# Attention and mixture-of-experts layer: a gather of its own for the last batch, the last batch pipelined and scattered by quarters, stores on two queues

### What is the reference?

```python
h2 = rms_norm(x, ffn_norm_g)                     # 256 tokens x 1024
x = x + hierarchical_moe(h2, ...)
# in it, for each expert e with its tokens xb:
a = xb @ w_gate[e]                               # 1024 x 256
u = xb @ w_up[e]                                 # 1024 x 256
y = (silu(a) * u) @ w_down[e]                    # 256 x 1024
# each row times its weight, added into its token's row
```

### What does the change do?

The gathers for batch 7 move from the end of batch 6 into its second and third expert, and go through bank 4 into `xg_last`. Batch 7 has a program of its own: `down` of an expert stands behind the `up` of the next; each `down` is evicted as four quarters of 256 columns that stay on the partitions they have, two copies instead of four; each expert is scattered by itself, by 32-row matmuls with `back_quarter`, a table that GpSimd builds behind batch 2. The loads of the last two experts are put in another order: gate and up of 30 and 31, then `down` of 30, then `down` of 31 in two halves. The result is evicted by VectorE and ScalarE, and stored in two pieces of 512 KB from two queues. The diff is cut to its core.

```diff
         key_w = sb("key_w", [P, 4, NT])
+        quarter_col = sb("quarter_col", [P, EB])
...
+        z0 = NT * D
+        y_quarter = in_zone(EB * 256).rearrange("p (e n) -> p e n", e=EB)
+        back_quarter = in_zone(EB * S).rearrange("p (e n) -> p e n", e=EB)
+        quarter_parts = in_zone(2 * S).rearrange("p (a n) -> p a n", a=2)
+        gT_last = in_zone(2 * C).rearrange("p (j n) -> p j n", j=2)
+        xg_last = in_zone(KT * P).rearrange("p (k n) -> p k n", k=KT)
...
-            with sp.Fori(5, NB) as b:
+            with sp.Fori(5, NB - 1) as b:
                 for i in range(EB):
                     reload(home_of(b, i)[0], EB * b - EB + i, EB * b + i)
+            last_homes = [home_of(NB - 1, i)[0] for i in range(EB)]
+            for i in (0, 1):
+                reload(last_homes[i], NE - 2 * EB + i, NE - EB + i)
+            for i in (2, 3):
+                sp.wait_ge(s["up_done"], NE - 2 * EB + i + 1)
+                load_expert(sp, last_homes[i], NE - EB + i)
+            sp.wait_ge(s["down_done"], NE - EB - 1)
+            load_down(sp, last_homes[2], NE - 2)
+            sp.wait_ge(s["down_done"], NE - EB)
+            for j, signal in enumerate((dn_in[last_homes[3]], s["dn_second"])):
+                sp.dma_start(down_w[last_homes[3]][:, j, :], a["w_down"][0, NE - 1, P * j:P * j + P, :]).then_inc(signal, 16)
...
-            for t in range(NT):
-                for hf in range(2):
-                    sp.wait_ge(s["y_out"], 2 * t + hf + 1)
-                    sp.dma_start(out[0, t * P:(t + 1) * P, 512 * hf:512 * hf + 512], staged[:, t, 512 * hf:512 * hf + 512]).then_inc(s["y_stored"], 16)
-            sp.wait_ge(s["y_stored"], 16 * 4)
+            sp.wait_ge(s["y_out"], 1)
+            sp.wait_ge(s["y_out_act"], 1)
+            sp.dma_start(out[0, 0:P, :], staged[:, 0, :]).then_inc(s["y_stored"], 16)
+            sp.wait_ge(s["y_stored"], 16 * 2)
         @block.gpsimd
...
+                step(pool.iota(quarter_col[C * i:C * i + C, :], [[KEY, EB]], base=(NE - EB) * KEY,
+                               channel_multiplier=1, allow_small_or_imprecise_dtypes=True))
...
+            pool.wait_ge(s["keybc_ready"], 2)
+            pool.wait_ge(s["down_done"], 3 * EB)
+            for w in range(EB):
+                for m in range(2):
+                    ins = pool.tensor_scalar(quarter_parts[:, m, :], key_bc[:, m, :, :].rearrange("p t n -> p (t n)"),
+                                             quarter_col[:, w:w + 1], None, ALU.is_equal)
+                step(ins)
+                for m in range(2):
+                    ins = pool.tensor_tensor(quarter_parts[:, m, :], quarter_parts[:, m, :],
+                                             key_bc[:, 2 + m, :, :].rearrange("p t n -> p (t n)"), ALU.mult)
+                step(ins)
+                ins = pool.tensor_tensor(back_quarter[:, w, :], quarter_parts[:, 0, :], quarter_parts[:, 1, :], ALU.add)
+                if w < EB - 1:
+                    step(ins)
+            ins.then_inc(s["quarter_ready"], 1)
...
-            batch(NB - 1, ahead=False)
+            def output_block(i):
+                act.wait_ge(s["down_done"], NE - EB + i + 1)
+                act.copy(y_quarter[2 * C:, i, :], B[7][2 * C:, 0:256]).then_inc(s["y_act"], 1)
+            def batch_last():
+                for i in range(EB):
+                    n = NE - EB + i
+                    act.wait_ge(s["up_done"], n + 1)
+                    act.wait_ge(s["fold_done"], n)
+                    act.copy(u_sb, B[5][:, :]).then_inc(s["u_ready"], 1)
+                    if i == 1:
+                        output_block(0)
+                    act.wait_ge(s["fold_done"], n + 1)
+                    act.wait_ge(s["g_ready"], n)
+                    act.activation(sil, B[6][:, 0:2 * C], ACT.Silu).then_inc(s["sil_ready"], 1)
+                    if i == 1:
+                        output_block(1)
+                output_block(2)
+                output_block(3)
+            batch_last()
             act.wait_ge(s["nb_ready"], 1)
             n_ov = act.value_load(nb_i[0:1, 0:1], min_val=0, max_val=OVB)
             with act.If(n_ov > 0):
                 with act.Fori(0, n_ov) as v:
                     batch(v + NB, ahead=False)
+                act.wait_ge(s["scat_done"], 4 * n_ov + 4 * NB)
+                act.copy(st[:, 157:158], eps[:, 0:1])
+            act.wait_ge(s["scat_done"], 4 * NB)
+            for t in range(NT):
+                act.copy(staged[:, t, 512:], B[2 * t + 1][:, :]).then_inc(s["y_out_act"], 1)
+            act.wait_ge(s["y_out_act"], 2)
+            act.wait_ge(s["y_out"], 2)
+            act.dma_start(out[0, P:, :], staged[:, 1, :]).then_inc(s["y_stored"], 16)
...
-            def gather(part):
+            def gather(part, bank=None):
+                bank = 5 - part if bank is None else bank
                 for k in range(4):
                     for t in range(NT):
-                        ins = pe_.matmul(B[5 - part][:, k * P:(k + 1) * P], hn[:, t, 4 * part + k, :], hot[:, t, :],
+                        ins = pe_.matmul(B[bank][:, k * P:(k + 1) * P], hn[:, t, 4 * part + k, :], hot[:, t, :],
                                          start=(t == 0), stop=(t == NT - 1))
                 ins.then_inc(s["gath_done"], 1)
...
+                x = xg_last if isinstance(b, int) and b == NB - 1 else xg
...
-                    if not ahead and gathered and i >= EB - 2:
-                        keep_busy(8, 4)
                     up(b, i)
                     if i < 2 and first:
                         key_rows(i)
...
                         scatter(b - 1)
                     if i > 0 and ahead:
                         down(b, i - 1, first)
-                    if i == EB - 1 and ahead:
+                    if apart and i in (1, 2):
+                        if i == 1:
+                            pe_.wait_ge(s["hot_ready"], b + 2)
+                        else:
+                            pe_.wait_ge(s["xg_ready"], 2 * b + 3)
+                        gather(i - 1, 4)
+                    if i == EB - 1 and ahead and not apart:
                         pe_.wait_ge(s["hot_ready"], b + 2)
                         pe_.wait_ge(s["u_ready"], n + 1)
                         gather(0)
                     fold(n, first and i == 0)
-                    if i == EB - 1 and ahead:
+                    if i == EB - 1 and ahead and not apart:
                         gather(1)
                     if not ahead:
-                        if gathered and i == EB - 1:
-                            keep_busy(4, 4)
                         down(b, i, first)
                 if ahead:
                     down(b, EB - 1, first)
                 else:
-                    if gathered:
-                        keep_busy(5, 4)
                     scatter(b)
+            def down_block(i):
+                n, weights = NE - EB + i, down_w[home_of(NB - 1, i)[0]]
+                pe_.wait_ge(s["g_ready"], n + 1)
+                pe_.wait_ge(dn_in[home_of(NB - 1, i)[0]], 16 * home_of(NB - 1, i)[1])
+                pe_.wait_ge(s["y_dve"], n)
+                pe_.wait_ge(s["y_act"], n)
+                for j in range(2):
+                    if i == EB - 1 and j:
+                        pe_.wait_ge(s["dn_second"], 16)
+                    for q in range(4):
+                        ins = pe_.matmul(B[7][C * q:C * q + C, 0:256], (gT_last if i == EB - 1 else gT)[:, j, :],
+                                         weights[:, j, 256 * q:256 * q + 256], start=(j == 0), stop=(j == 1), skip_group_check=True)
+                ins.then_inc(s["down_done"], 1)
+            def scatter_quarters(i):
+                n = NE - EB + i
+                pe_.wait_ge(s["y_dve"], n + 1)
+                pe_.wait_ge(s["y_act"], n + 1)
+                pe_.wait_ge(s["quarter_ready"], 1)
+                for r in range(2):
+                    if r:
+                        pe_.wait_ge(s["quarter_round"], i + 1)
+                    for q in range(4):
+                        t, hf = (q + r + i) % 2, q // 2
+                        ins = pe_.matmul(acc[t][hf][:, 256 * (q % 2):256 * (q % 2) + 256],
+                                         back_quarter[C * q:C * q + C, i, t * P:(t + 1) * P], y_quarter[C * q:C * q + C, i, :],
+                                         start=False, stop=False, skip_group_check=True)
+                    if r == 0:
+                        ins.then_inc(s["quarter_round"], 1)
+                    elif i == EB - 1:
+                        ins.then_inc(s["scat_done"], 4)
+            def batch_last():
+                b = NB - 1
+                n = EB * b
+                up(b, 0)
+                scatter(b - 1)
+                fold(n, False)
+                up(b, 1)
+                down_block(0)
+                fold(n + 1, False)
+                scatter_quarters(0)
+                down_block(1)
+                keep_busy(2, 4)
+                up(b, 2)
```

(71 more changed lines are left out.)

### What does the profiler show before the change?

One profiled execution on the slowest core, in us unless ns is written; L12 is line 12 of the kernel. 1 busy time (PEld: TensorE's weight loads), 2 busy tenths in 40 slices (PEclk: granted clock), 3 DMA queues, 4 the chain that ended last, 5 costly groups with the idle time before them and its releaser, 6 DMA issues.

```text
span 364.4 us, 6134 instructions
## 1 busy us (share of the span) xinstructions
PE 335.3 (92%) x2256; PEld 191.8 (53%) x2256; DVE 146.6 (40%) x436; ACT 108.9 (30%) x291; POOL 61.7 (17%) x117
## 2 busy tenths in 40 slices
PE   8999999598999999999999999999896797598794
PEld 8544455356654446856556574565452363263552
DVE  3002756856843456326525234352251161135213
ACT  4006255445732026033132231413111221122210
POOL 0061956355773000000000000400000000000000
PEclk9999999989999998999999999999898799989998
DMA  8899500008961999579999999999999999999913
GB/s 302 323 416 417 208 0 2 1 2 322 383 235 32 420 426 419 202 273 387 417 420 422 421 420 419 418 414 416 416 419 420 416 416 419 418 419 416 411 57 120
DMA packets 26681, 117.37 MB, mean 322 GB/s; under 512 B 5664, under 2 KB 6176, under 8 KB 18464
## 3 DMA queue, kind: packets, MB, share of 16 engines
q1 hardware_dynamic: 26224, 116.81, 79.4%
q10 hardware_dynamic: 432, 0.22, 0.2%
HBM read 115.97 MB, written 1.05 MB: 321 GB/s over the span
## 4 chain that ended last, share of the span: by engine, by line
PE 67%; DMA 19%; DVE 6%; ACT 3%; issue 2%; POOL 2%; SPq 1%; DVEq 0%; ACTq 0%; POOLq 0%
DMA ring<-in_w_up 19%; PE bank L1014 12%; PE bank L881 8%; PE bank L765 7%; PE bank L1041 6%; PE bank L970 5%; PE bank L1024 5%; PE bank L1052 5%; PE bank L772 4%; PE bank L746 3%; PE bank L947 2%; PE bank L796 1%; ACT zone L639 1%; PE bank L939 1%; PE bank L802 1%
## 5 line engine op out<-in xcount | busy, mean ns | idle before, releaser
L1014 PE MATMUL bank<-ring,x_sb 128*32 128x512 f32 x432 | 56.9, 648 | 12.9 <-DMA ring<-in_w_up 12.9
L1422 DVE COPY zone<-bank 32x256 f32<-32x256 f32 x64 | 26.7, 417 | 72.8 <-PE bank L1041 72.3
L715 ACT COPY zone<-bank 128x512 f32<-128x512 f32 x32 | 18.7, 585 | 78.0 <-PE bank L1014 76.3
L1024 PEld LDWEIGHTS bank<-const,zone 128*128 128x128 f32 x256 | 31.6, 191 | 14.3 <-ACT zone L715 9.8
L1024 PE MATMUL bank<-const,zone 128*128 128x32 f32 x256 | 33.0, 273 | 2.1 <-ACT zone L715 2.1
L706 ACT COPY zone<-bank 32x256 f32<-32x256 f32 x64 | 23.3, 364 | 32.7 <-PE bank L1041 32.3
L970 PE MATMUL bank<-zone,actT 128*128 128x128 f32 x256 | 32.3, 280 | 0.0
L1041 PE MATMUL bank<-ring,zone 128*32 128x256 f32 x432 | 30.2, 399 | 1.7 <-DVE zone L1415 1.7
L970 PEld LDWEIGHTS bank<-zone,actT 128*128 128x128 f32 x256 | 29.8, 192 | 3.1 <-issue 2.2
L772 PE MATMUL bank<-ring,actT 128*128 128x512 f32 x64 | 29.9, 614 | 0.0
L1014 PEld LDWEIGHTS bank<-ring,x_sb 128*32 128x32 f32 x432 | 12.3, 113 | 33.2 <-issue 17.1
(11 more groups left out here) (211 smaller groups left out, 390.5 us busy)
## 6 DMA issues: line engine op xcount, KB each, us to landing
ring<-in_w_gate SPq DMA_DIRECT2D x27, 1024.0 KB, 17.6
ring<-in_w_up SPq DMA_DIRECT2D x27, 1024.0 KB, 20.0
ring<-in_w_down SPq DMA_DIRECT2D x27, 1024.0 KB, 17.8
ring<-in_w_in SPq DMA_DIRECT2D x8, 512.0 KB, 11.2
ring<-in_w_out SPq DMA_DIRECT2D x2, 2048.0 KB, 19.7
ring<-in_w_in SPq DMA_DIRECT2D x8, 464.0 KB, 8.4
zone<-in_w_gate SPq DMA_DIRECT2D x2, 1024.0 KB, 10.5
zone<-in_w_up SPq DMA_DIRECT2D x2, 1024.0 KB, 13.2
```

Of the source, the lines that this page charges most:

```text
L715: act.copy(u_sb, B[5][:, :]).then_inc(s["u_ready"], 1)
L1014: ins = pe_.matmul(B[5][C * j:C * j + C, :].rearrange("p (g n) -> p g n", g=2), xg[:, k, C * i:C * i + C], weights[:, k, :, :], start=(k < ...
L1024: ins = pe_.matmul(B[6][:, C * c:C * c + C], u_sb[:, P * c:P * c + P], const[:, CS:CS + C], start=True, stop=True)
L1422: ins = dve.tensor_copy(y_sb[C * i:C * i + C, 256 * q:256 * q + 256], B[7][C * q:C * q + C, 0:256])
```

### How fast was the old version?

| | before |
|---|---|
| median of the runs | 366.81 us |
| the profiled execution, its time | 366.42 us |
| its span | 364.4 us |
| TensorE busy (share of the span) | 335.3 us (92%) |
| VectorE / ScalarE / GpSimd busy | 146.6 / 108.9 / 61.7 us |
| moved by DMA, mean rate | 117.37 MB, 322 GB/s |
| granted clock of TensorE, mean | 0.969 |

### Faster or slower?

Faster: a run takes 0.92% less time than it did.

The changed kernel takes 363.53 us (median of 7 runs, 362.69 to 364.96) against 367.48 us for 7 runs of the kernel before on the same chips: a ratio of 0.9908 with a 95% interval of 0.9884 to 0.9932. The 6.5 us that were forecast came to about 3.4 by this ratio, and to 4.0 between the two medians.

What follows compares the result with a forecast made beforehand. The weights' stream was taken as the bound until 349 us, then the last batch's serial work; weights near 344, downs to 350.2, then eviction, scatter, evictions and stores gave 357.7 against 364.4. Predicted 360.3 us, 8 in 10 between 358.0 and 363.3.

Steps and rivals of the forecast that it cites:

- The weights' stream bounds the batches and is not shortened: Expert weights arrive at 400 to 430 GB/s until 345 us; no bytes are removed, so the stream's end stays at 349.
- The gathers out of the place between the batches: Moving two gathers, 2.0 us each, from between the batches was to help the last batch keep up with the stream.
- The weights of the last `up` land near 344 us: Gate and up of expert 31 precede both last downs; at 2.5 us per MB they land near 344 us.
- Up, copy, fold, two downs in 6.2 us: Last experts: up 1.9, copy 0.6, fold 1.1, down 1.0, eviction 0.45, down 1.0, ending at 350.2 us with handoffs.
- The quartered scatter as short as a `down`, 1.1 us behind an eviction of 0.5: After the last down: eviction 0.5 us, then a quartered scatter with as many short passes as a down, estimated 1.1 us.
- Evictions of 1.4 us: After the last scatter, two evictions of 0.69 us on each of two engines take 1.4 us.
- Last eviction to the end 4.0 us as before, and 0.5 for larger stores: At the kernel's end, the old 4.0 us from last eviction to the end stays, with 0.5 us added for larger stores.
- the forecast end of the span at 357.7 us: The summed tail ends the profiled span at 357.7 us against 364.4, so 6.7 us less.
- The way to slower that I named: Moved gathers delay the ring-freeing ups, the stream gets 4 us holes, half-clock tail adds 5 us: 369.5 us; slower 0.07.

### Why was the prediction right in its direction and wrong in its size?

The main cause of the measured outcome is the start of the last expert's `up`. It moved from 349.34 to 345.56 us, which is 3.8 us, while the tail behind it grew from 15.1 to 15.9 us; together that is the 2.9 us between the spans of the two profiled executions. Over all runs the ratio is 0.9908 [0.9884, 0.9932]. The `up` moved because the last batch now reaches it when its weights land, and because these land at 345.5 instead of 347.2 us.

Two parts of the change have to come together for it. With the old order of the last loads the changed kernel lost its whole gain (1.0034 [1.0000, 1.0067]): the last `up` waited 2.6 us for weights. When the wait was filled with constant matmuls, the ratio was 0.9966 [0.9941, 0.9992]; so about 2.1 us of the old order's cost are the later landing, and 2.5 us go with the idle TensorE, each uncertain by some 1.5 us. With the new order put alone into the kernel before, it became slower (1.0045 [1.0020, 1.0069]), since there the `down` of expert 30 stands ahead of the last `up` and waits for its own weights.

Step by step, as the prediction put it:

- **The weights' stream bounds the batches and is not shortened: right.** It runs at about 400 to 430 GB/s until 345 us in both traces, and the rate is down to nothing by about 350.
- **The gathers out of the place between the batches, named as part of what lets the last batch keep up: no gain.** With the gathers put back the time was 363.0 us against 363.5. TensorE waits 2.9 us for weights ahead of three `up`s of the last batch, and the gathers' delay disappears in these waits.
- **The weights of the last `up` land near 344 us: the step that failed first.** I took 349 us, where the rate in slices of 2 us had fallen to almost nothing, for the end of the stream, and went back 2 MB at 2.5 us each. The weights landed at 345.5, 1.5 us later. The 2.5 us for each megabyte held; the end did not. The two halves of the last `down` are the last loads of the changed kernel; they were issued at 326.5 and 330.4 us and landed 22.8 and 20.1 us later, at 349.3 and 350.5:

```profile
L442 SPq DMA_DIRECT2D ring<-in_w_down x2: 1193/2540/3886, 326.5 to 330.4; - x2
...
DMA to landing us min/median/max: 20.1/21.4/22.8
```

From 345.5 to 350.5 are the 5.0 us for 2 MB. In the kernel before the last load landed at 349.7, so half of the miss stood in its trace. The rate of the changed kernel from 340 to 352 us, in slices of 0.3 us, shows why it can't be read as a landing:

```profile
GB/s 382 410 410 437 396 369 437 396 396 396 410 396 437 369 396 437 396 423 382 437 437 273 246 273 287 259 150 123 96 109 96 55 27 0 0 0 0 0 0 0
```

The slices from 345.4 us on sum to 0.98 MB, although 2 MB were issued behind those weights. So about half of the later loads had arrived before the earlier one was complete, and the rate falls in steps from 346.3 to 349.9 us. A load arrives in parts that end far apart: the trace keeps the time of each of the sixteen increments of its semaphore, and those of the `down` of expert 30 run from 344.2 to 348.0 us, those of the last load before the change from 346.5 to 349.7. A load has landed with the last of them. The Trainium skill, "DMA: Bandwidth & Descriptors", section "Why a DMA increments its semaphore by 16 and not by 1", says that a transfer runs on up to 16 engines that finish independently and that its semaphore counts them all; the trace agrees, with sixteen increments spread over 3.8 us.

- **Up, copy, fold, two downs in 6.2 us: nearly right.** They took 6.5 us.
- **The quartered scatter as short as a `down`, 1.1 us behind an eviction of 0.5: mis-sized.** From the last `down` to the end of the last scatter it was 2.7 us. There are two scatters left, not one (the eviction stands beside the first), and each has a handoff between its two rounds, for which the weight loads wait 0.5 us. Two rounds apart took 0.69 and 0.76 us, two without a handoff between them 1.19, so I estimate a handoff at 0.3 us. The quarters are worth their place all the same: with one full scatter in the last batch the kernel took 365.8 us (0.9966 [0.9943, 0.9989]), 1.7 us of it in the tail of its profiled execution, and there the last `up` ran in part at the lower clock, 3.60 us instead of 1.97, behind an idle wait of 2.3 us in which the small scatters no longer stood; that execution was a long one, 1.7 us above the median. The Trainium skill, "TensorEngine Tiling (Array Packing)", section "Restrictions and Gotchas", says that different row tiles cannot access one PSUM bank at the same time and that software has to see to it. That is what the handoff keeps apart here, in four waits of 0.5 us; no run leaves it out.
- **Evictions of 1.4 us: right**, they took 1.3.
- **Last eviction to the end 4.0 us as before, and 0.5 for larger stores: mis-sized.** It took 5.4 us. Before, the banks of the accumulator came free one after the other and the first store went 2.5 us ahead of the last eviction's end; with quarters all four banks come free at once, and it goes 0.6 us ahead. The two queues and the larger pieces are at most a part of it: with the four stores of 256 KB on one queue this stretch took 4.7 us in the trace, and the time was 363.65 us, the same within its interval (0.9916 [0.9885, 0.9947]). The Trainium skill, "DMA: Bandwidth & Descriptors", section "Issuing engines are not separate DMA queues", says that issuing from several engines saves only the time of issuing; the times agree within that interval.

The four misses, 1.5 us for the landing, 0.3 for the downs, 1.1 for the scatter and 0.9 for the store, less 0.1 at the evictions, sum to 3.7 to 3.8 us, the distance between the forecast end of the span at 357.7 us and the measured 361.5.

The way to slower that I named, holes in the stream and a tail at half clock, did not come: the stream has no holes and the clock was 1.00 from 330 us to the end of the matmuls. The clock does matter in this stage, though: the traces of two variants show it lower behind an idle wait, and filling the wait of a third took some 2.5 us off. GpSimd's new tables (17 us more busy time) lie between 233 and 250 us, over 85 us ahead of their first use at 336.8.

What stays open: the lower clock behind the wait of the old load order was not seen in a trace, since the profiled execution of that kernel was its fastest; that it is the clock rests on the filled wait and on the traces of the two other slower variants. The mean granted clocks of whole runs don't settle it: runs of 364.9 to 366.9 us with the wait show 0.952 to 0.972, those with the wait filled 0.956 to 0.971. Why the last loads landed 0.8 us later than in the kernel before (350.5 against 349.7) was not tested. Nor was it tried to let the banks come free one by one with quartered scatters.

### What carries over to other kernels?

At the end of a stream of loads, ask which load the longest chain of work waits for, and put that one first; but the order pays only once the work keeps pace with the stream, and it harms where an operation of the serial chain waits for what was moved behind. Count back from the landing of the last load and not from where the byte rate runs out: before the change the rate was almost nothing from 349 us on and the last load landed at 349.7; after it the rate was at nothing from 349.9 and the last load landed at 350.5. A saving in the last operation counts only if what follows it, here the first store, can start earlier by as much.

### What did the runs show of the hardware?

- In a full stream of about 418 GB/s the last loads landed 2.5 us per megabyte apart (345.5, 348.0, 349.3 and 350.5 us), each with its last part: the sixteen increments of the semaphore of one `down` of 1 MB spread over 3.8 us, and over 3.2 us for the last one before the change. When the weights of the last `up` had landed, about half of the 2 MB behind them had already arrived (0.98 MB left).
- Behind an idle TensorE the clock was lower in two traces: after 2.3 us the 16 matmuls of the last `up` took 3.60 us at a granted clock of 0.67 in that stretch, against 1.97 us at 1.00, and after 2.1 us a `down` took 1.94 instead of 1.07 us (0.76). In a third trace the clock stayed at 1.00 behind 2.6 us of idling; filling that wait with constant matmuls brought the kernel from a ratio of 1.0034 to 0.9966.
- Storing 1 MB took 5.3 to 6.5 us from the first issue to the end of the program, in two pieces or in four, from one queue or two. The end waits for one late part: of the semaphore's increments by the stores, all but one had come by 362.4 us before the change, the last at 364.0; after it, by 360.2 and at 361.1.
